# Gated delta rule: the next head's decays, Grams and matrix placed beside the levels and scan of the present head

## The edit

The work of head h+1 that needs nothing of head h (its norms, the scaled k and q, the differences, the exponentials, the Gram of k and the matrix) is placed among the levels and the scan of head h, in the programs of TensorE, VectorE and ScalarE. All its spreads and products go through one PSUM bank, number 7, one after the other. k, the decays of scores and of q, and both forms of the inverse have two buffers each, for even and odd heads; those of the odd heads lie in the place of h_hi and h_lo. The decay is taken once as an exponential, from which the matrix and the scores are both made. Beta is no longer spread over partitions: it scales the matrix's rows as a column in the operation that multiplies by the Gram, and u as ScalarE copies it out of PSUM, so that the rows of beta, their product, and GpSimd's v times beta go away. In the first step of the scan the solve takes a plain copy of v. The loop takes two heads in a turn for three turns, and the last two heads are written out behind it. The diff, cut to its core (eight columns of indentation taken off); left out are the semaphores' and the views' declarations, and two lines that put beta on the other side in the blocks of 16:

```diff
-h_hi = sb("h_hi", [P, KC, T], F32R)
-h_lo = sb("h_lo", [P, KC, T], F32R)
+with ExitStack() as region:
+    h_hi = sb("h_hi", [P, KC, T], F32R, region)
+    h_lo = sb("h_lo", [P, KC, T], F32R, region)
+with ExitStack() as region:
+    odd_inv = sb("odd_inv", [P, 2, NT, P], F32, region)
+    odd_inv_t = sb("odd_inv_t", [P, 2, NT, P], F32, region)
+    odd_qk_decay = sb("odd_qk_decay", [P, 2, NT, P], F32, region)
+    odd_q_decay = sb("odd_q_decay", [P, 2, T], F32, region)
+    odd_k_head = sb("odd_k_head", [P, T], F32, region)
+    v_first = sb("v_first", [P, 2, P], F32, region)
+    minus_beta = sb("minus_beta", [P, NT, 2 * H], F32, region)
+sb("h_place", [P, 2 * KC, T])
...
-        with pool.Fori(0, H) as h:
-            pool.wait_ge(norm_spread, h + 1)
-            for form, m in enumerate((inv, inv_t)):
+        def expand(h, p):
+            whole = [P, NT, P // BASE, BASE]
+            for form, m in enumerate((invs[p], invs_t[p])):
                 for d in range(2):
-                    whole = [P, NT, P // BASE, BASE]
-                    last = pool.tensor_tensor(m[:, d].rearrange("p t (b c) -> p t b c", c=BASE),
-                                              base_inv[:, form, d, :, ds(h, 1), :].to_broadcast(whole),
-                                              blocks[:, :].rearrange("p (b c) -> p b c", c=BASE).unsqueeze(1).to_broadcast(whole), ALU.mult)
-            last.then_inc(inv_begun, 1)
-            pool.wait_ge(inv_begun, h + 1)
-            for d in range(2):
-                for t in range(NT):
-                    last = pool.tensor_tensor(v_beta[:, d, t:t + 1], v_tok[:, t, ds(h, 1)],
-                                              beta[:, t, ds(h + d * H, 1)].unsqueeze(2).to_broadcast([P, 1, P]), ALU.mult)
-            last.then_inc(v_beta_ready, 1)
-            pool.wait_ge(v_beta_ready, h + 1)
+                    pool.tensor_tensor(m[:, d].rearrange("p t (b c) -> p t b c", c=BASE),
+                                       base_inv[:, form, d, :, ds(h, 1), :].to_broadcast(whole),
+                                       blocks[:, :].rearrange("p (b c) -> p b c", c=BASE).unsqueeze(1).to_broadcast(whole), ALU.mult)
+            pool.tensor_copy(v_first[:, p:p + 1], v_tok[:, SCAN[0][0], ds(h, 1)]).then_inc(inv_begun, 1)
+
+        expand(0, 0)
+        expand(1, 1)
+        with pool.Fori(1, H // 2) as i:
+            for p in range(2):
+                pool.wait_ge(head_done, 2 * i + p)
+                expand(2 * i + p, p)
...
-        with act.Fori(0, H) as h:
...
-            for d in range(2):
-                act.activation(qk_decay[:, d], qk_decay[:, d], ACT.Exp).then_inc(decay_ready, 1)
-            for d in range(2):
-                act.activation(q_decay[:, d, TP:T], bank[2 + d][:, TP:T], ACT.Exp).then_inc(q_exp_ready, 1)
+        def exponentials(n, q, d):
+            act.wait_ge(diff_ready, 2 * n + d + 1)
+            act.activation(scores[q][:, d], scores[q][:, d], ACT.Exp).then_inc(decay_ready, 1)
+            act.activation(q_decays[q][:, d, TP:T], bank[7][:, TP:T], ACT.Exp).then_inc(q_exp_ready, 1)
+
+        def head(h, p, more):
...
+            if more:
+                exponentials(h + 1, 1 - p, 0)
             for k in range(NT):
                 for d in range(2):
                     act.wait_ge(u_ready, 6 * h + 2 * k + d + 1)
                     if k == 2:
                         act.wait_ge(o_added, 6 * h + d + 1)
-                    act.activation(u_sb[:, k % 2, d], u_bank(k, d)[:, 0:P], ACT.Copy).then_inc(u_copied, 1)
+                    act.activation(u_sb[:, k % 2, d], u_bank(k, d)[:, 0:P], ACT.Copy,
+                                   scale=beta[:, SCAN[d][k], ds(h + d * H, 1)]).then_inc(u_copied, 1)
                 if k == 1:
+                    if more:
+                        exponentials(h + 1, 1 - p, 1)
                     act.wait_ge(state_in, 16 * h + 16)
                     for d in range(2):
                         act.wait_ge(s_added, 4 * h + d + 1)
                         act.activation(s_out[:, d], bank[4 + d][:, 0:P], ACT.Copy).then_inc(s_stored, 1)
             act.wait_ge(o_added, 6 * h + 6)
             act.activation(o_all[:, ds(h, 1)], bank[6][:, 0:T].unsqueeze(1), ACT.Copy).then_inc(head_done, 1)
+
+        for d in range(2):
+            exponentials(0, 0, d)
+        with act.Fori(0, H // 2 - 1) as i:
+            for p in range(2):
+                head(2 * i + p, p, True)
+        for p in range(2):
+            head(H - 2 + p, p, p == 0)
...
-        dve.scalar_tensor_tensor(minus_beta_g[:, :, :], beta[:, :, :], -1.0, g_decay[:, :, :], ALU.mult, ALU.mult).then_inc(gate_v, 1)
-        dve.wait_ge(gate_v, 14)
+        dve.tensor_scalar(minus_g[:, :, :], g_decay[:, :, :], -1.0, None, ALU.mult).then_inc(gate_v, 1)
+        dve.wait_ge(unit_used, u0 + DN_BLOCKS)
+        dve.tensor_scalar(minus_beta[:, :, :], beta[:, :, :], -1.0, None, ALU.mult).then_inc(gate_v, 1)
+        dve.wait_ge(gate_v, 15)
...
-        with dve.Fori(0, H) as h:
-            dve.wait_ge(norm_spread, h + 1)
-            dve.tensor_tensor(k_head[:, :].unsqueeze(1), qk[:, ds(h + H, 1)], bank[0][:, 0:T].unsqueeze(1), ALU.mult).then_inc(qk_ready, 1)
-            dve.tensor_tensor(q_head[:, :].unsqueeze(1), qk[:, ds(h, 1)], bank[1][:, 0:T].unsqueeze(1), ALU.mult).then_inc(qk_ready, 1)
-            dve.wait_ge(rows_spread, 2 * h + 1)
+        def scale_k(n, q):
+            dve.wait_ge(norm_spread, 2 * n + 1)
+            dve.tensor_tensor(k_heads[q][:, :].unsqueeze(1), qk[:, ds(n + H, 1)], bank[7][:, 0:T].unsqueeze(1), ALU.mult).then_inc(qk_ready, 1)
+
+        def scale_q(n):
+            dve.wait_ge(norm_spread, 2 * n + 2)
+            dve.tensor_tensor(q_head[:, :].unsqueeze(1), qk[:, ds(n, 1)], bank[7][:, 0:T].unsqueeze(1), ALU.mult).then_inc(qk_ready, 1)
+
+        def differences(n, q, d):
+            dve.wait_ge(rows_spread, 2 * n + d + 1)
+            for t in range(NT):
+                last = dve.scalar_tensor_tensor(scores[q][:, d, t], bank[7][:, t * P:(t + 1) * P], g_col[:, t, ds(n + d * H, 1)],
+                                                never[:, d], ALU.subtract, ALU.add)
+            last.then_inc(diff_ready, 1)
+
+        def matrix(n, q):
+            dve.wait_ge(kk_ready, n + 1)
             for d in range(2):
+                dve.wait_ge(decay_ready, 2 * n + d + 1)
                 for t in range(NT):
-                    last = dve.scalar_tensor_tensor(qk_decay[:, d, t], bank[2 + d][:, t * P:(t + 1) * P], g_col[:, t, ds(h + d * H, 1)],
-                                                    never[:, d], ALU.subtract, ALU.add)
-                last.then_inc(diff_ready, 1)
-            dve.wait_ge(kk_ready, h + 1)
+                    last = dve.scalar_tensor_tensor(decay[:, d, t], scores[q][:, d, t], minus_beta[:, t, ds(n + d * H, 1)],
+                                                    bank[7][:, t * P:(t + 1) * P], ALU.mult, ALU.mult)
+                last.then_inc(a_step, 1)
+
+        def head(h, p, more, select_next):
+            dve.wait_ge(qk_product, h + 1)
             for d in range(2):
-                dve.wait_ge(decay_ready, 4 * h + d + 1)
-                dve.scalar_tensor_tensor(decay[:, d], decay[:, d], -1.0, tiles(bank[6]), ALU.mult, ALU.mult).then_inc(a_step, 1)
-            for d in range(2):
-                dve.wait_ge(a_step, 4 * h + d + 1)
-                dve.tensor_tensor(decay[:, d], decay[:, d], tiles(bank[4 + d]), ALU.mult).then_inc(a_step, 1)
-
-            for d in range(2):
-                dve.wait_ge(decay_ready, 4 * h + 3 + d)
-                dve.tensor_tensor(qk_decay[:, d], qk_decay[:, d], tiles(bank[7]), ALU.mult)
-            for d in range(2):
-                dve.wait_ge(q_exp_ready, 2 * h + d + 1)
-                dve.tensor_tensor(q_decay[:, d, TP:T], q_decay[:, d, TP:T], q_head[:, TP:T], ALU.mult).then_inc(q_decay_ready, 1)
+                dve.tensor_tensor(scores[p][:, d], scores[p][:, d], tiles(bank[7]), ALU.mult).then_inc(scored, 1)
             for n in range(BASE_LEVEL, LEVELS):
                 m = n - BASE_LEVEL
                 for d in range(2):
                     there = every_other(masks[:, 2 * m + 1 - d], n, 1 - d).unsqueeze(1).to_broadcast([P, NT, P >> (n + 1), 1 << n])
-                    inv_there = every_other(inv_t[:, d], n, 1 - d)
+                    inv_there = every_other(invs_t[p][:, d], n, 1 - d)
                     dve.wait_ge(t_ready, h * (2 * UPPER) + 2 * m + d + 1)
                     dve.memset(carrier[:, 2 * m + d:2 * m + d + 1], 0.0)
                     dve.copy_predicated(inv_there, there, every_other(tiles(bank[4 + d]), n, 1 - d)).then_inc(t_joined, 1)
@@ -1312,20 +1343,45 @@
                             last = dve.tensor_scalar(k_decay[:, d, k], bank[6][:, t * P:(t + 1) * P], end_decay[:, t, ds(h + d * H, 1)],
                                                      None, ALU.mult)
                     last.then_inc(k_decay_ready, 1)
-                if m == 1:
```

(175 more changed lines are left out.)

## The computation

```python
def delta_rule_chunked(q, k, v, log_a, beta, s0):
    ...
    g = jnp.cumsum(log_a, axis=-1)
    diff = g[..., :, None] - g[..., None, :]
    dec_incl = jnp.exp(jnp.where(incl, diff, -jnp.inf))
    dec_strict = jnp.where(strict, dec_incl, 0.0)
    a_mat = beta[..., :, None] * jnp.einsum("bhnid,bhnjd->bhnij", k, k) * dec_strict
    rhs = jnp.concatenate([beta[..., None] * v, (beta * jnp.exp(g))[..., None] * k], -1)
    sol = lax.linalg.triangular_solve(eye + a_mat, rhs, left_side=True, lower=True, unit_diagonal=True)
    u_t, w_t = sol[..., :dv], sol[..., dv:]
    p_mat = jnp.einsum("bhnid,bhnjd->bhnij", q, k) * dec_incl
    qg = q * jnp.exp(g)[..., None]
    kd = k * jnp.exp(g_last - g)[..., None]
    ...
    def step(s, inp):
        u = ut - jnp.einsum("bhck,bhkv->bhcv", wt, s)
        o = jnp.einsum("bhck,bhkv->bhcv", qt, s) + jnp.einsum("bhij,bhjv->bhiv", pt, u)
        s = gt[..., None, None] * s + jnp.einsum("bhck,bhcv->bhkv", kt, u)
        return s, o
```

## The kernel as it stood

| | before |
|---|---|
| time, median of 3 runs | 1921.97 us (1919.72 to 1922.42) |
| the profiled execution's own time | 1926.03 us |
| its span in the trace | 1924.3 us |
| PE busy | 1811.4 us (94%) |
| PEld busy | 1664.8 us (87%) |
| DVE busy | 1028.3 us (53%) |
| ACT busy | 788.7 us (41%) |
| POOL busy | 265.9 us (14%) |
| chain that ended last | PE 76%, DVE 14%, issue 3%, ACT 2%, DMA 2% |

### One profiled run, no edit

One profiled execution on the slowest core, in us unless ns is written; L12 is line 12 of the kernel. 1 busy time (PEld: TensorE's weight loads), 2 busy tenths in 40 slices (PEclk: granted clock), 3 DMA queues, 4 the chain that ended last, 5 costly groups with the idle time before them and its releaser, 6 DMA issues.

```text
span 1924.3 us, 30512 instructions
## 1 busy us (share of the span) xinstructions
PE 1811.4 (94%) x11079; PEld 1664.8 (87%) x11079; DVE 1028.3 (53%) x1780; ACT 788.7 (41%) x1238; POOL 265.9 (14%) x317
## 2 busy tenths in 40 slices
PE   5999999987799999999999999899899999999998
PEld 3899999676578999988999998888788867999997
DVE  4433444899683344455444448766555447443444
ACT  2333332655453444235444326454444335444322
POOL 2000000576320000010000003000222222000001
PEclk8999999998899999999999999999899889999999
DMA  9764444754556443456444445422000024444440
GB/s 323 220 217 129 118 135 142 252 191 126 170 197 207 127 127 114 140 168 195 131 129 117 135 142 146 131 56 66 9 11 11 11 92 130 118 122 131 133 127 35
DMA packets 369962, 254.13 MB, mean 132 GB/s; under 512 B 9716, under 2 KB 350308, under 8 KB 369892
## 3 DMA queue, kind: packets, MB, share of 16 engines
q1 hardware_dynamic: 369104, 252.89, 43.2%
q10 hardware_dynamic: 787, 0.32, 0.1%
HBM read 250.55 MB, written 2.62 MB: 132 GB/s over the span
## 4 chain that ended last, share of the span: by engine, by line
PE 76%; DVE 14%; issue 3%; ACT 2%; DMA 2%; SPq 1%; DVEq 0%; POOL 0%; ACTq 0%
PE bank L1476 22%; PE bank L1478 22%; PE bank L1477 22%; DVE conv L1065 3%; PE bank L1539 2%; DVE tap_odd L1065 2%; DVE w_lo L969 2%; DMA mod_raw<-in_w_mod 1%; SPq L458 1%; PE bank L1747 1%; DVE rstd L1033 1%; PE bank L1503 1%; PE bank L1681 1%; PE bank L1715 1%; PE bank L1724 1%
## 5 line engine op out<-in xcount | busy, mean ns | idle before, releaser
L1476 PE MATMUL bank<-h_hi,w_hi 128*128 128x384 f32 x1920 | 656.2, 342 | 5.6 <-POOL h_lo L587 3.0
L1478 PE MATMUL bank<-h_hi,w_lo 128*128 128x384 f32 x1920 | 645.4, 336 | 0.0
L1477 PE MATMUL bank<-h_lo,w_hi 128*128 128x384 f32 x1920 | 645.0, 336 | 0.0
L969 DVE TENSOR_TENSOR w_lo<-w_raw,w_hi 128x1024 fp32r<-128x1024 f32 x336 | 430.5, 1303 | 191.3 <-ACT w_hi L712 189.6
L712 ACT ACTIVATE w_hi<-w_raw 128x1024 fp32r<-128x1024 f32 x336 | 344.3, 1050 | 314.4 <-PE bank L1478 295.0
L1476 PEld LDWEIGHTS bank<-h_hi,w_hi 128*128 128x128 f32 x1920 | 362.9, 189 | 40.3 <-issue 31.1
L1477 PEld LDWEIGHTS bank<-h_lo,w_hi 128*128 128x128 f32 x1920 | 363.1, 189 | 0.1
L1478 PEld LDWEIGHTS bank<-h_hi,w_lo 128*128 128x128 f32 x1920 | 362.6, 189 | 0.0
L1478 PE MATMUL bank<-act_hi,w_lo 128*128 128x384 f32 x704 | 235.9, 335 | 0.0
L1477 PE MATMUL bank<-act_lo,w_hi 128*128 128x384 f32 x704 | 235.8, 335 | 0.0
L1476 PE MATMUL bank<-act_hi,w_hi 128*128 128x384 f32 x704 | 235.8, 335 | 0.0
(11 more groups left out here) (305 smaller groups left out, 1796.2 us busy)
## 6 DMA issues: line engine op xcount, KB each, us to landing
w_raw<-in_ffn_w_in SPq DMA_DIRECT2D x176, 512.0 KB, 4.7
mod_raw<-in_w_mod SPq DMA_DIRECT2D x132, 512.0 KB, 5.5
w_raw<-in_ffn_w_out SPq DMA_DIRECT2D x64, 448.0 KB, 3.5
w_raw<-in_ffn_w_out SPq DMA_DIRECT2D x32, 512.0 KB, 3.7
w_raw<-in_dn_w_in SPq DMA_DIRECT2D x32, 512.0 KB, 4.0
w_raw<-in_cv_w SPq DMA_DIRECT2D x24, 512.0 KB, 4.1
mod_early<-in_w_mod SPq DMA_DIRECT2D x12, 512.0 KB, 9.7
w_raw<-in_dn_w_out SPq DMA_DIRECT2D x8, 512.0 KB, 4.0
```

The source lines that it names most:

```text
L969: dve.tensor_tensor(w_lo[:, slot], w_raw[:, slot], w_hi[:, slot].bitcast(F32), ALU.subtract).then_inc(w_lo_ready, 1)
L1476: pe.matmul(ps, w_hi[:, w_slot, k], a_hi, start=start, stop=False)
L1477: pe.matmul(ps, w_hi[:, w_slot, k], a_lo, start=False, stop=False)
L1478: return pe.matmul(ps, w_lo[:, w_slot, k], a_hi, start=False, stop=stop)
```

## Expected

The prediction took the eight-head loop as bound by engine-to-engine latency: 15 us saved over seven heads, plus 1 us in the last, less 2 us for head 0's start, 14 us, giving 1908 us, 8 in 10 between 1897 and 1918.

## Measured

Run time stayed within half a per cent, down by 0.32%.

| | before | after |
|---|---|---|
| median | 1922.40 us (1918.30 to 1928.56, 20 runs) | 1916.97 us (1914.93 to 1920.80, 20 runs) |
| ratio to before | | 0.9968, 95% interval 0.9960 to 0.9976 |
| span of the traced execution | 1924.3 us | 1915.2 us |
| the loop, from the first head's start to the last copy of outputs | 193.31 us | 186.35 us |

A forecast was written before the change was run, and what follows sets the result against it.

The forecast's parts named there:

- the serial start of head 0: Before the loop's overlap begins: head 0's front runs with nothing to hide it, costing 2 us once.
- the spreads laid between the levels and into the scan: In each head: spreads going one by one through one bank lengthen levels and scan by an estimated 1 us.
- A head in the middle of the loop: Per head: 5.7 + 0.7 us removed, about 4 to 4.5 us back; near 2.1 us saved, 15 us over seven heads.
- Hiding the front: In each head: the stretch from k scaled to the first level's matmul goes behind levels and scan, removing some 5.7 us.
- The wait of the scan for the state's copy: On ScalarE: the next head's second exponentials go ahead of the state's copy, delaying it by 1 to 1.4 us.
- the 5.71 us of the front: Before the change, from k scaled to the first level's matmul; TensorE mostly waits for differences, exponentials and products.
- The last head: End of the loop: it carries no next head's work, so it saves 1 us more.
- The rival of the prediction: One bank's chain outlasts the levels and scan hiding it: 1 us a head more than before, 1930 us; slower 0.04.
- The table load of 1.28 us: In the single bank's chain of spreads, scale, difference and exponential: a load said to lie inside it, 1.28 us.

## Looking back

### Why the prediction missed

The forecast was 1908 us, from 14 us saved; the time came out at 1917.0 us, 5.4 us below before. The direction and the idea held, that a head's front can be hidden beside the levels and the scan of the head before it. Two terms of the sum were too small: the serial start of head 0, put at 2 us, which cost 6.5 us, and the spreads laid between the levels and into the scan, put at 1 us a head, which cost some 2.5 us.

**The main cause.** The loop's gain is small because head 0 now pays the new front in the open. Its spreads, scalings, differences, exponentials and Gram go through one PSUM bank, each waiting for the reader of the last, and the first of them waits until the inverted blocks are stored, while the kernel before spread its two norms ahead of that. From its first spread to its first level it is 13.7 us instead of 9.5 us, and the first spread starts 0.45 us behind the loop's start instead of 1.8 us ahead of it. So the first level comes 14.2 us behind the loop's start (1357.50 to 1371.69 us) instead of 7.7 us. The kernel before, TensorE alone, from the first spread to the first level of head 0:

```profile
1356.19 0.68 PE L1681 MATMUL bank<-qk_rnorm_hi,sel_qk 16*128 16x384 f32 x1
...
1365.69 2.93 PE L1715 MATMUL bank<-h_full,square 128*128 128x128 f32 x12 [1.67 <-DVE square L1291]
```

These 6.5 us stand against the 2 us that the prediction put for the serial start. With head 0's spreads in four banks and its two norms spread ahead of that store again, head 0 took 30.0 us instead of 37.7 us and the kernel 1911.0 us, 6 us less. Of the 7.75 us, 5.3 us are the shorter chain and 2.3 us the earlier start.

The term was guessed, not summed. An estimate could have been made from the trace of before: four spreads at 0.6 us, two scalings at 0.56 us and 0.55 us, two sets of differences at 0.82 us (half of 1.64 us), two pairs of exponentials at 0.84 us (0.52 us and 0.32 us), and 0.3 to 0.5 us to cross to or from TensorE, eight times, come to some 10 us, ahead of the matrix's six operations, which took 1.64 us.

Head 0 as a whole took 37.7 us instead of 28.0 us. The other 3.2 us of these 9.7 us are the work of head 1, laid beside its levels and scan (23.5 us from the first level to the copy of outputs, against 20.3 us). Heads 1 to 6 carry such work too, and head 7 does not.

**The low clock was not it.** TensorE ran at 1.2 GHz (granted 0.50) through this front, but so it did through the front of head 0 before, and through the shorter front with four banks. Sixteen matmuls put into its waits left the clock there through all four spreads; the front took 14.0 us, and the 2.0 us by which head 0 became shorter lie behind it. The kernel took 1917.1 us, no less than without them.

**A head in the middle of the loop** was forecast to save 2.1 us and saved 1.2 us (23.05 to 21.84 us). Hiding the front did what was expected: from the scan's last correction to the next first level it is 3.48 us (1414.14 to 1417.62 us), where it was 8.02 us. What failed is the size of the spreads. They were put at 1 us for levels and scan together; the levels alone grew by 2.0 us (10.63 to 12.59 us), as TensorE takes its work in order and each of the three spreads between them holds it for 0.55 us, and the fourth holds it for another 0.54 us in the scan. In the last head, which has none of them, the levels took 10.46 us; no run moved the spreads elsewhere. The wait of the scan for the state's copy, behind the next head's exponentials, was foreseen, at 1 to 1.4 us; with the copy put first a head took 0.7 us less, so it was smaller than forecast. One reading of the trace of before was wrong as well: in the 5.71 us of the front TensorE does not mostly wait, it is busy for 4.04 us of them and waits 1.67 us for the matrix.

**The last head** was forecast to save 1 us more than the others and saved 5.2 us (23.06 to 17.90 us). With no next head beside it, it shows what the new form is worth without its overlays: levels of 10.46 us and a scan of 6.75 us to the copy of outputs.

**The sum.** Without a dip of the clock, before would take 189.4 us in the loop and after took 186.35 us, 3.0 us less: heads 1 to 6 save 7.6 us, head 7 5.2 us, head 0 costs 9.7 us. The forecast had 12.6, 3.1 and 2 us for the same three. So 10.7 us are missing: 4.5 us by the serial start, 5.0 us in heads 1 to 6, and 3.2 us by the work laid beside head 0, of which head 7, free of such work, gives back 2.1 us more than forecast.

The kernel's 5.4 us are more than these 3.0 us, and where the rest comes from is not shown. A lower clock may be part of it: in both traces of the kernel before one head met one, which cost it 3.9 us in one and 1.35 us in the other, while no head behind the first met one in the five traces with the overlap in place (the changed kernel and four variants). But the kernel outside the loop took 1728.9 to 1732.5 us in these seven traces, which is as large a spread. With the overlap taken away the clock was granted at 0.66 to 0.89 in nine of the ten stretches of 20 us from 1400 to 1600 us, it fell in each head's bare front, and the kernel took 1991 us. The two dips of the kernel before look different: each began at a Gram of k, behind 2 us or more in which TensorE worked without a break, and ahead of the wait for the matrix. What sets them off, and how often they come in untraced executions, is open. The Trainium skill ("TensorE: Matmul & The Clock Gate", section "What's actually happening") says that the throttled state is the default and activity releases it. The bare fronts agree, with TensorE busy for 5.9 of 13.1 us in one of them and a granted clock of 0.65; the two dips do not show it.

**The rival of the prediction**, that the chain in one bank would run longer than the levels and scan that hide it and bring 1930 us, did not come about: laid bare, the front takes 13.1 us, against some 21 us to hide it in, and it is hidden in heads 1 to 7. The table load of 1.28 us that it put inside the chain does not happen: before there was one in each head, after there is one at the start of head 0, beside its first spread, and none in a later head.

Both losses can be mended apart: with head 0's spreads in four banks, its norms ahead of the store and the state's copy first, the kernel took 1906.0 us, with a ratio of 0.9904 to before.

### What to carry to other kernels

A pipeline over n items pays its prologue once in the open, and the layout that suits the overlapped part (one bank, used in turn) can make that prologue much longer than the stage it replaces: sum it link by link, and let the first item use the banks that are still free. What is laid into an engine that works in order can cost its full issue time in each turn, as the spreads did here at 0.55 us each, unless it falls into a wait that is there already. When the order of a loop's first item changes, look also at what its first step now waits for. Put the copy that the present item waits for ahead of the next item's work on the same engine.

### What the runs showed of the hardware

ScalarE's copy of u out of PSUM (128x128) took 278 ns before and 367 ns after, when its scale became a column of beta: 89 ns more, in three steps of every head's scan, for a multiplication that seemed free. The Trainium skill ("ScalarE: Activation LUTs", section "What ACT_TABLE_LOAD costs") puts each pointer operand at about 93 ns, and the trace agrees.
